# Expert 3 fixed as the fourth expert, its gate read ahead of the routing's end, the router's scratch moved

**Profiler page.** One profiled execution on the slowest core, in us unless ns is written; L12 is line 12 of the kernel. 1 busy time (PEld: TensorE's weight loads), 2 busy tenths in 40 slices (PEclk: granted clock), 3 DMA queues, 4 the chain that ended last, 5 costly groups with the idle time before them and its releaser, 6 DMA issues.

```text
span 691.8 us, 15670 instructions
## 1 busy us (share of the span) xinstructions
PE 639.5 (92%) x6047; PEld 435.2 (63%) x6048; DVE 388.6 (56%) x773; ACT 219.7 (32%) x449; POOL 75.8 (11%) x129
## 2 busy tenths in 40 slices
PE   3889999999999899999999976879999999999984
PEld 0377666677777777777778854545556665656563
DVE  0193555467689886467567577744333343433466
ACT  0161544477755565545550042000000000000022
POOL 0032001000000000000000001212222222222220
PEclk9999999999999999999999986989999999999998
DMA  9979856242245342322389899999999999999973
GB/s 323 379 225 318 271 188 213 98 111 74 62 153 167 128 155 66 88 61 92 97 297 418 281 397 418 395 421 416 360 419 418 420 417 420 418 420 419 419 311 122
DMA packets 84026, 188.06 MB, mean 272 GB/s; under 512 B 7050, under 2 KB 59370, under 8 KB 69652
## 3 DMA queue, kind: packets, MB, share of 16 engines
q1 hardware_dynamic: 68892, 152.91, 58.8%
q0 software_dynamic: 7056, 27.41, 10.9%
q10 hardware_dynamic: 8040, 7.23, 3.0%
HBM read 173.99 MB, written 13.54 MB: 271 GB/s over the span
## 4 chain that ended last, share of the span: by engine, by line
PE 75%; DVE 8%; DMA 6%; ACT 5%; issue 5%; SPq 0%; ACTq 0%; POOL 0%; DVEq 0%; POOLq 0%
PE psum L1728 20%; PE psum L1738 9%; PE psum L1500 9%; PE psum L1501 8%; PE psum L1502 8%; DMA ada<-in_ada_w_dram 3%; PE psum L1638 2%; PE psum L1639 2%; PE psum L1640 2%; PE psum L1442 2%; PE psum L1774 2%; DMA fin<-y_d,yrow 1%; PE psum L1546 1%; PE psum L1574 1%; PE psum L1584 1%
## 5 line engine op out<-in xcount | busy, mean ns | idle before, releaser
L1728 PE MATMUL psum<-wu,xs 128*32 128x256 f32 x1280 | 150.3, 389 | 0.0
L1500 PE MATMUL psum<-uh,whi 128*128 128x512 f32 x336 | 137.7, 410 | 0.0
L1501 PE MATMUL psum<-ul,whi 128*128 128x512 f32 x336 | 131.4, 391 | 0.0
L1502 PE MATMUL psum<-uh,wlo 128*128 128x512 f32 x336 | 131.4, 391 | 0.0
L1728 PE MATMUL psum<-wg,xs 128*32 128x256 f32 x864 | 100.5, 385 | 6.4 <-DVE xs L1301 2.2
L1301 DVE STREAM_TRANSPOSE xs<-xring 128x256 f32<-128x256 f32 x40 | 26.2, 656 | 108.8 <-PE psum L1728 105.6
L964 DVE TENSOR_TENSOR wlo<-raw,whi 128x1024 fp32r<-128x1024 f32 x42 | 51.3, 1223 | 61.6 <-ACT whi L699 61.4
L889 ACT ACTIVATE hsil<-psum 64x256 f32<-64x256 f32 x40 | 15.1, 377 | 221.1 <-PE psum L1728 221.1
L1728 PEld LDWEIGHTS psum<-wg,xs 128*32 128x32 f32 x864 | 54.8, 111 | 47.0 <-issue 18.1
L1738 PE MATMUL psum<-wd,hT 128*32 128x256 f32 x1280 | 77.1, 379 | 1.3 <-DMA wd<-in_moe_w_down_dram 1.3
L1500 PEld LDWEIGHTS psum<-uh,whi 128*128 128x128 f32 x336 | 63.5, 189 | 19.7 <-issue 7.1
(11 more groups left out here) (293 smaller groups left out, 815.9 us busy)
## 6 DMA issues: line engine op xcount, KB each, us to landing
wu<-in_moe_w_up_dram SPq DMA_DIRECT2D x32, 1024.0 KB, 18.5
wd<-in_moe_w_down_dram SPq DMA_DIRECT2D x32, 1024.0 KB
wg<-in_moe_w_gate_dram SPq DMA_DIRECT2D x22, 1024.0 KB, 17.7
raw<-in_w_in_dram SPq DMA_DIRECT2D x42, 512.0 KB, 4.0
ada<-in_ada_w_dram POOLq DMA_DIRECT2D x12, 1024.0 KB, 7.0
wg_later<-in_moe_w_gate_dram SPq DMA_DIRECT2D x10, 1024.0 KB
ada<-in_ada_w_dram SPq DMA_DIRECT2D x8, 1024.0 KB, 15.2
y_d<-ysb ACTq DMA_DIRECT2D x144, 32.0 KB
```

Source lines behind the costliest of these rows:

```text
L1500: mmul(bank[s % 2], h[:, k, :], uh[:, k, :], start=(k == 0), stop=False)
L1501: mmul(bank[s % 2], h[:, k, :], ul[:, k, :], start=False, stop=False)
L1502: ins = mmul(bank[s % 2], l[:, k, :], uh[:, k, :], start=False, stop=(k == KT - 1))
L1728: ins = mmul(psum[32 * g:32 * g + 32, 0, 0:256].rearrange("p (a m) -> p a m", a=2), xs[:, k, :], w[:, g % 2], start=(k == 0), stop=(k == K ...
```

**Old kernel.**

- time, median of 3 runs: 690.63 us (689.61 to 693.71)
- the profiled execution: its own time, its span: 693.89 us, 691.8 us
- PE busy: 639.5 us, 92%
- DVE busy: 388.6 us, 56%
- mean DMA rate, whole span: 272 GB/s
- 400 to 410 us: PE busy, DMA share, rate: 8.57 us, 1.02, 396 GB/s
- 420 to 430 us: 7.84 us, 1.01, 419 GB/s
- 430 to 440 us (two stretches of 5 us): 4.05 and 3.19 us, 1.00 and 1.01, 402 and 379 GB/s
- 450 to 460 us: 5.21 us, 1.02, 420 GB/s
- 460 to 480 us: 19.89 us, 1.02, 418 GB/s
- 520 to 560 us: 39.42 us, 1.02, 418 GB/s

**Computes.**

```python
N_EXPERTS, N_GROUPS, EXPERTS_PER_GROUP, TOP_K, EXPERT_FF = 16, 4, 4, 2, 512

def _grouped_moe(u, router_w, router_b, w_gate, w_up, w_down):
    t = u.reshape(b * s, d)
    scores = jax.nn.softmax(t @ router_w + router_b, axis=-1)
    grouped = scores.reshape(-1, N_GROUPS, EXPERTS_PER_GROUP)
    g_sel = jnp.argmax(lax.top_k(grouped, TOP_K)[0].sum(-1), axis=-1)
    in_group = jnp.take_along_axis(grouped, g_sel[:, None, None], axis=1)[:, 0]
    w_top, i_top = lax.top_k(in_group, TOP_K)
    ...
    h = silu(einsum('td,edf->tef', t, w_gate)) * einsum('td,edf->tef', t, w_up)
    out = einsum('tef,efd->td', h * combine[..., None], w_down)

# the layer
x = LayerNorm(ALPHA * x + gate1 * token_mixing(x * (1 + scale1) + shift1))
u = x * (1 + scale2) + shift2
x = LayerNorm(ALPHA * x + gate2 * _grouped_moe(u, ...))
```

**Change tried.** Four experts instead of three have a fixed place: expert 3 is always the fourth, and twelve are ordered by count. SyncE requests the gate of expert 3 (2 MiB, into `wg0_later`) right after the gate of expert 2, and no longer after `ctrl_done`, `wcol_ps` and `route_done`; its up and down are requested where they were. The router's scratch, which lay at R_A where that gate lands, goes to five other places: two stretches in R_T beside the later `scat` tiles, the part of the constants that held the bias table, 2 KB at R_T + 19 KB (`at_blk`, and `at_w` over it), and R_W + 32 KB for `at_pos`, where `u2_3` lay; ScalarE therefore waits for the store of `u2_3` before it writes `at_pos`.

```diff
@@ -86,7 +86,8 @@
 
 FIRST, MORE, LAST, NUM, ORDER = 0, NE, 2 * NE, 3 * NE, 3 * NE + 1
 NCTRL = ORDER + NE
-NFREE = NE - 3
+NFIXED = 4
+NFREE = NE - NFIXED
 
 
 def constants():
@@ -272,50 +273,8 @@
         lgT = [at(R_T + 37 * KB + 512 * i, f"lgT{i}", [P, P])[0] for i in range(2)]
         x1, _ = at(R_U, "x1", [P, NT, D])
 
-        def route(name, shape, dt=F32):
-            t, route.at = at(route.at, name, shape, dt)
-            route.at = (route.at + 31) // 32 * 32
-            return t
-        route.at = R_A
-
         rw = small("rw_sb", [P, KT, 32])
         rbr = small("rbr_sb", [1, NE])
-        lg_ = route("lg_", [P, NT, NE])
-        sc = route("sc", [P, NT, NE])
-        cge = route("cge", [P, 256])
-        cgt = route("cgt", [P, 256])
...
-        wtok = route("wtok", [P, 2, NT])
-
-        assert route.at <= R_A + 16 * KB, route.at - R_A
 
         wgu, wdn = [], []
         for i, homes in enumerate(((R_Q, R_U + 16 * KB, R_Y), (R_Z, R_Z + 16 * KB, R_T), (R_B, R_W, R_W + 16 * KB))):
@@ -347,12 +306,58 @@
         tokf, o = at(o, "tokf", [P, TCOL])
         o = (o + 31) // 32 * 32
         iota_tok, o = at(o, "iota_tok", [P, P])
-        scat = []
+        scat, scat_at = [], (o + 31) // 32 * 32
         for i in range(NT - 1):
             t_, o = at(o, f"scat{i}", [P, 4, P])
             scat.append(t_)
         assert o <= R_T + 38 * KB
         scat.append(at(R_T + 16 * KB, "scat_last", [P, 4, P])[0])
+
+        def route(name, shape, dt=F32):
+            t = nc.alloc_sbuf_tensor_at(name, shape, dt, offset=route.at)
+            route.at = (route.at + (2 if dt == BF16 else 4) * int(np.prod(shape[1:])) + 31) // 32 * 32
+            assert route.at <= route.end, name
+            return t
+
+        route.at, route.end = scat_at, R_T + 33 * KB
+        iota = route("iota", [P, 64 + P])
+        low_b = route("low_b", [P, P], BF16)
+        ones_b = route("ones_b", [P, P], BF16)
+        route.end = R_T + 38 * KB
+        route.at = max(route.at, R_T + 33 * KB)
+        lg_ = route("lg_", [P, NT, NE])
+        sc = route("sc", [P, NT, NE])
+        cge = route("cge", [P, 256])
+        rank = route("rank", [P, NT * GRP, EPG])
+        sel = route("sel", [P, NT * GRP, EPG])
+        gsc = route("gsc", [P, NT, GRP])
+        grank = route("grank", [P, NT, GRP])
+        mm = route("mm", [P, NT, NE], BF16)
+        r2 = route("r2", [P, 2, NT, NE])
+        cntq = route("cntq", [P, NE])
+        ovc = route("ovc", [P, NE])
+        key, smaller, down2, ends, pos_e, blocks, first_e = [route(n, [P, NE]) for n in
+                                                             ("key", "smaller", "down2", "ends", "pos_e", "blocks", "first_e")]
+        ctrlf = route("ctrlf", [P, NCTRL])
+        wr = route("wr", [P, 2, NT])
+        wsum = route("wsum", [P, NT])
+        pr = route("pr", [P, 2, NT])
+        fr = route("fr", [P, 2, NT])
+        wb = route("wb", [P, 2, NT])
+        yrf = route("yrf", [P, 2, NT])
+        yrs = route("yrs", [P, 2, NT])
+        whole = route("whole", [P, 15])
+        first_late = route("first_late", [P, 1])
+        red = route("red", [P, 2, NT])
+        prq = route("prq", [P, 2, NT])
+        wtok = route("wtok", [P, 2, NT])
+        route.at, route.end = R_S + 4 * C_HOT, R_S + 4 * C_TOK
+        cgt = route("cgt", [P, 256])
+        t128 = route("t128", [P, 2, NT, NE])
+        route.at, route.end = R_T + 19 * KB, R_T + 21 * KB
+        at_blk = route("at_blk", [P, 2, NT, TCOL], F32R)
+        at_w = at(R_T + 19 * KB, "at_w", [P, 2, NT, TCOL])[0]
+        at_pos = at(R_W + 32 * KB, "at_pos", [P, 2, NT, P], F32R)[0]
 
         g2r, be2r = g1r, b1r
         fsum = small("fsum", [P, NT, 3])
@@ -522,6 +527,9 @@
             sp.dma_start(iota_tok[:, :], consts[:, C_SEQ:C_SEQ + P]).then_inc(ln1_in, 16)
             for half in range(2):
                 piece(2, 2, 0, half)
+            for half in range(2):
+                sp.wait_ge(gu_in[0][half], 32)
+                piece(3, 0, 0, half)
             sp.wait_ge(S["part_ps"], 3)
             sp.wait_ge(S["fin_n"], NT)
             for t in range(2):
@@ -540,12 +548,6 @@
             sp.wait_ge(S["ctrl_done"], 1)
             def expert_at(i):
                 return sp.value_load(ctrl[0:1, i], min_val=3, max_val=NE - 1)
-
-            e = expert_at(slice(ORDER + 3, ORDER + 4))
-            sp.wait_ge(S["wcol_ps"], 1)
-            sp.wait_ge(S["route_done"], 1)
-            for half in range(2):
-                piece(e, 0, 0, half)
 
             def last_block(i):
                 return sp.value_load(ctrl[0:1, i], min_val=0, max_val=NBLK - 1)
@@ -875,6 +877,7 @@
             act.wait_ge(S["rt_exp"], 1)
             A(tiny[:, 0, :], tiny[:, 0, :], ACT.Silu).then_inc(S["rt_exp"], 1)
             act.wait_ge(iota_in, 16)
+            act.wait_ge(u2_st[NT - 1], 16)
             act.wait_ge(S["pr_done"], 1)
             for t in range(NT):
                 for r in range(2):
@@ -1235,11 +1238,11 @@
             dve.wait_ge(S["dve_order"], k_pr)
             k_wb = mark(V.tensor_scalar(prq[:, :, :], pr[:, :, :], 1.0 / SUB, None, ALU.mult))
             ebc = cst[:, C_EXP:C_EXP + NE]
-            free = slice(3, NE)
+            free = slice(NFIXED, NE)
             dve.wait_ge(S["dve_order"], k_ovc)
             k_key = mark(V.scalar_tensor_tensor(key[:, :], ovc[:, :], float(NE), ebc, ALU.mult, ALU.add))
             mark(V.tensor_scalar(blocks[:, :], ovc[:, :], 1.0, None, ALU.add))
-            mark(V.tensor_copy(pos_e[:, 0:3], ebc[:, 0:3]))
+            mark(V.tensor_copy(pos_e[:, 0:NFIXED], ebc[:, 0:NFIXED]))
             dve.wait_ge(S["dve_order"], k_wb)
             within = cgt[:, 0:15 * 2 * NT].rearrange("p (m j) -> p m j", j=15)
             k_wb = mark(V.tensor_tensor(within, prq[:, :, :].rearrange("p r t -> p (r t)").unsqueeze(2).to_broadcast([P, 2 * NT, 15]),
@@ -1260,7 +1263,7 @@
             mark(V.tensor_scalar(ends[:, free], smaller[:, free], 0.0, float(NFREE), ALU.is_equal, ALU.mult))
             dve.wait_ge(S["dve_order"], k_d)
             chain(V.scalar_tensor_tensor(down2[:, free], smaller[:, free], 2.0, down2[:, free], ALU.mult, ALU.min))
-            chain(V.scalar_tensor_tensor(pos_e[:, free], down2[:, free], 2.0, ends[:, free], ALU.add, ALU.add))
+            chain(V.scalar_tensor_tensor(pos_e[:, free], down2[:, free], float(NFIXED - 1), ends[:, free], ALU.add, ALU.add))
             square = [P, NE, NE]
             earlier = cge[:, 0:NE * NE].rearrange("p (e f) -> p e f", f=NE)
             chain(V.tensor_tensor(earlier, pos_e[:, :].unsqueeze(2).to_broadcast(square),
```

**Outcome.** Slower: a run takes 0.54% more time than it did.

The changed kernel took 693.84 us (median of 7 runs, 691.63 to 697.59), the kernel before 691.96 us beside it (7 runs, 689.31 to 694.35). The ratio is 1.0054, with a 95% interval of 1.0031 to 1.0077: slower by about half a per cent, which is 3.7 us. The profiled execution of the changed kernel took 697.16 us, its span is 695.1 us.

The account below looks back on a forecast made before the run. It took SyncE's DMA queue (about 420 GB/s from 400 us) and, from the fourth expert on, TensorE as full. The sum was 690.6 + 3.5 us, less some slack, giving 693.5 us, range 687.5 to 697.5 us.

Parts of the forecast that it names:

- the queue is full and its order is what counts: SyncE's DMA queue, about 420 GB/s from 400 us: no bytes removed, 2 MiB moved ahead of expert 1's weights.
- the forecast's 5.0 us: SyncE's DMA queue: everything between the gate's new and old places lands 5.0 us later.
- the 4.79 us wait before the fourth expert: TensorE before block 4: its data are there by about 447 us, so the wait has another cause and stays.
- The rival that the forecast priced at 685.5 us: Before block 4: the 4.79 us await the fourth expert's gate; early reading removes them and the slow clock; no separate chance.
- the order of the experts and the moved scratch cost nothing: New expert order leaves TensorE full; moved scratch and the wait for the store of u2_3 also cost nothing.
- just in time: Expert 1's up lands at 439.4 instead of 434.4 us, for block 1's second half, which begins at 438.05 us.
- 3 to 4 us late: Block 2, at 443.66 us before, starts 3 to 4 us late behind VectorE's late rows; handed to the end.
- the 3.9 us of the forecast: VectorE's rows g1r and b1r: landing moves from about 437 to 442 us, while VectorE needs them at 438.13 us.
- the sum: Whole kernel: 690.6 + 3.5 us, less some slack, is 693.5 us.

**Why the prediction was right, and where it was off.**

The forecast was 693.5 us, about 3 us slower, because 2 MiB of weights requested early would push back what stands behind them in SyncE's DMA queue. The kernel took 693.84 us against 691.96 us; the ratio is 1.0054 (1.0031 to 1.0077), which is 3.7 us, and the two medians are 1.9 us apart.

**The main cause** is what the early read put behind itself in the queue: the rows g1r and b1r (gain and bias of the first LayerNorm), which VectorE needs before it goes on to the tokens of the third block of the experts. In the changed kernel b1r landed at 443.56 us and VectorE stood idle for 6.82 us; the third block started 19.23 us after the first one's first product instead of 12.71. With the gate's request put back alone, the kernel took as long as before (0.9998), and with the gate requested early but behind the rows, too (0.9999). These two show that the place in the queue makes the cost; both also bring expert 1's up back in time. Two others point at the rows. In the kernel before, late rows alone, every weight on time, made it slower by 0.90%. When VectorE was made to wait for the rows a block later, with the queue as in the changed kernel, the loss was gone within the interval (1.0003, 0.9978 to 1.0029). What the late up alone would cost no run shows: in the changed kernel it would have held the third block up by about 2.2 us (an estimate from the trace), which the longer wait for the rows covers.

**That the queue is full and its order is what counts** held. From 400 to 450 us it moves 396 to 426 GB/s in the changed kernel, where 2 MiB take 5.0 us at 420 GB/s, and what stands behind them lands later. The delay was more than the forecast's 5.0 us: from issue to landing b1r took 26.4 us in the changed kernel and 24.8 us with the same queue and VectorE waiting a block later, against 18.2 us with the gate's request put back. Where the 1.6 to 3.2 us beyond 5.0 come from is open. The Trainium skill, "DMA: Bandwidth & Descriptors", section "Queues, rings and completion order", says that on each engine the descriptors of a ring are consumed in ring order, and that the engine goes round between rings by packets; by that rule, a transfer put ahead in SyncE's queue delays all that is issued there later. The trace agrees: expert 1's up, landed by 434.4 us before, was waited for until 440.77 us.

**That the 4.79 us wait before the fourth expert is not for its weights** held. The forecast had only arithmetic for it: by the bytes ahead of them the weights are there by 447 us, and the wait begins at 454.48 us. In the changed kernel the queue was empty at 454 us (0 GB/s), so all that had been requested had landed, and TensorE still waited 3.90 us from 461.94 us on. With the gate requested early behind the rows the wait was 3.62 us. In the kernel before, with all later weights held back until the fourth expert's first gate and up were done, it was 2.87 us, while the queues were all but empty (14 and 16 GB/s). So the change had nothing to win there. (The rival that the forecast priced at 685.5 us would have been worth more by its own terms: 4.79 us of wait and 2.82 us of slow clock, 6.48 against 3.66 us, off 690.6 us are 683.0 us.) What the wait is for is likely TensorE's own code: in seven traces TensorE resumed 3.75 to 3.86 us after a packet of instructions showed in the DMA queues, where it first jumps over the code of a loop, and that queue has no packets at all in the later passes. The Trainium skill, "Runtime: NRT & Kernel Launch", section "Instruction fetch mechanics", says that a taken branch to code outside the pages held forces a fetch before execution goes on, in blocks of 16 KiB. The packet of 0.02 MB agrees with that; that the engine waits for this packet is not shown by any run here.

**That the order of the experts and the moved scratch cost nothing** held: with both kept and only the gate's request put back the ratio was 0.9998 (0.9976 to 1.0020), and TensorE was busy for over 39.4 of every 40 us from 480 to 640 us in the changed kernel.

**Two more terms were off**, besides the 5.0 us. Expert 1's up was called just in time. It was not: TensorE waited for it 2.93 us before the second block, where the kernel before has 1.81 us for other reasons, and 1.00 us in the middle of it. That block started 1.2 us later than before, counted from the first block. And the third block was forecast 3 to 4 us late; the profile has 6.5 us. VectorE comes to the rows at 436.8 us and not at 438.13 us (the routing ended earlier in this execution, and the landing of b1r did not move with it), which adds 1.4 us, and b1r landed at 443.56 and not at 442 us, which adds 1.6 us; with the 3.9 us of the forecast this is the idle time of 6.82 us. The clock fell to half during TensorE's 4.36 us without a product (granted clock 0.50 from 447 to 453 us) and cost the third block another 2.3 us, which the sum had left out. The total came out near the forecast because part of this is given back: the profiled execution before had its own half-clock stretch in the fourth expert's first block (6.48 us against 3.66 us after), and a longer wait ahead of it, and its gather of the experts' outputs before the final sum took 9.20 us against 8.13 us. From the first block to the final sum the two profiled executions are 4.7 us apart (236.7 against 232.0); they are single executions, and that of the changed kernel (697.16 us) lies above its median. So the size of the sum was partly luck; its sign and its cause were not.

**What to carry to other kernels.**

When a DMA queue is full, an early request is not free: list what it pushes back and who needs that first. Here 2 MiB that nobody waited for went ahead of 1 MiB of rows that VectorE needed at once; put behind those rows, the early request cost nothing and won nothing. Before hiding a wait by an earlier load, check that it is a wait for that load: add up the bytes ahead of it from a known landing, and distrust "issue". An engine that works in order, as VectorE here, turns a late side task (the residual) into a late main task, so small late inputs of side work belong early in the queue.

**What the hardware showed that was not expected.**

- A wait of TensorE of 2.87 to 4.79 us at the same place in seven kernels, with the DMA queue full and nearly empty alike, that ends 3.75 to 3.86 us after a packet of instructions. With the queue full and the early gate undone it was 2.94 us, with the queue all but empty 2.87 us.
- The change's slow part came with half clock: behind 4.36 us without a product, gate and up of a block took 5.99 us instead of 3.66 us. In the five kernels of the experiments, with waits of 2.87 to 3.62 us before the fourth expert's first block, the same 64 products took 5.23 to 5.39 us, but 3.66 us after the 3.90 us of the changed kernel, where the granted clock stayed at 1.00. So the length of the idle time alone does not tell whether the clock falls.
- One profiled execution does not stand for a kernel's time. With the early gate undone, the sixth block of tokens started 2.5 us sooner than in the kernel before and the final sum 2.2 us sooner, yet over 10 runs the ratio was 0.9998 (0.9976 to 1.0020).
